# Loading and pre-normalizing the next pass's x tiles inside the current pass's down-projection loop of a hybrid decoder layer

## The chip, the cores and the metric

The kernel runs on all 8 cores of one Trainium2 chip, the same program on each, every core with its own sequence. The metric is the device time of the slowest core in microseconds (us). Five engines appear in the trace: PE (matrix multiply; its weight loads are shown as PEld), DVE (vector), ACT (scalar functions), POOL (the general engine, which also issues some DMAs) and SP (which only issues DMAs). Each engine runs its own list of instructions strictly in the order in which the program wrote them, and waits on semaphores where an operand comes from another engine or a DMA.

## What is computed

One decoder layer. Per core there are 2048 prompt rows and 128 sample rows of 1024 features. The parts of the reference that matter here:

```
mod = (silu(c) @ w_ada + b_ada);  sh1, sc1, g1, sh2, sc2, g2 = split(mod, 6)
h  = rmsnorm(x, norm_pre_mix) * (1 + sc1) + sh1          # pre-norm of the mixer
z  = h @ w_in;  zq, zf, zi, zg, zu, zv = split(z)
m  = concat(hgrn2(zq, zf, zi, zg), chunk_mlp(zu, zv)) @ w_out
x  = x + g1 * rmsnorm(m, norm_post_mix)
h2 = rmsnorm(x, norm_pre_ffn) * (1 + sc2) + sh2
f  = (silu(h2 @ w_gate) * (h2 @ w_up)) @ w_down          # w_down: 2816 x 1024
x  = x + g2 * rmsnorm(f, norm_post_ffn)                  # this is the output y
```

## The kernel before

The 17 tiles of 128 rows are worked in three passes of 6, 6 and 5 tiles (`PASS_TILES`); the last tile of the third pass is the sample tile. Every pass goes through the same stages: load of its x tiles into `xres`, pre-norm, the mixer's projections and recurrence, the out-projection with its post-norm, a second pre-norm, gate and up projections, and the down projection with its post-norm and the store of the result.

`Sched` records the program: each `S.op` or `S.dma` appends one instruction to one engine's list and, ahead of it, the waits that its buffers (`reads`, `writes`) ask for. So the order in which the Python code calls `S.op` is the order on each engine, and nothing is reordered later.

**Down projection (L955 to L966).** For each tile `li`, PE runs 44 matmuls (two halves of 22, L961) into two PSUM banks. `post_norm_res` (L886 to L908) follows: ACT squares both halves (L891), DVE adds and scales the sums (L894, L896), POOL takes the power -0.5 (L898), DVE scales each half with the gate row into `ftmp` (L903), POOL adds it to `xres` (L906). Then SP stores the tile from `xres` to `yp` (L966). PE goes on with the next tile's 44 matmuls without waiting for any of this, since the next banks are free.

**Head of a pass (L558 to L566).** SP loads the pass's x tiles into the same `xres` slots (L560), each after the store from that slot has landed. POOL issues three weight loads into `warena`, the region that held `w_down`: `wz_i` (L562, 1 MB), `wz_v` (L563, 1 MB) and `wo_sb` (L564, 2 MB). `pre_norm` over all tiles follows: ACT squares every tile (L458), then there is one DVE scale (L460) and one POOL power (L462) for all of them, and per tile DVE scales x into one of two `xsr` slots (L471), PE transposes it in 8 blocks (L482), DVE multiplies with `Gpre` into `ftmp` (L500) and POOL adds the shift into `aT` (L504). The first matmuls of the mixer are the `wz_i` products (L579), which read `aT` tile by tile and `wz_i`.

PSUM banks come from a ring (`next_bank(6)`), two for a tile in both `pre_norm` and the down projection; `ftmp` and `xsr` are rings of two.

Of the kernel before, what the change touches and what calls it, by code (L numbers as in the profile page):

```python
# [148 lines left out]
def bc(ap, dims):  # L149
    return bass.AP(ap.tensor, ap.offset, [ap.ap[0]] + [list(d) for d in dims])  # L150
# [5 lines left out]
def build_nc(debug=False):  # L156
# [15 lines left out]
    with ExitStack() as es:  # L172
        S = Sched(nc, es)
        T = lambda name, shape, dt: es.enter_context(nc.sbuf_tensor(name, shape, dt))

        xres = T("xres", [128, NTL, D], F32);          b_x = [Buf("x%d" % i) for i in range(NTL)]
# [24 lines left out]
        Gpre = T("Gpre", [128, 8, 17], F32); Gpf = T("Gpf", [128, 8, 17], F32)  # L201
# [87 lines left out]
        def actT(j, c0, n):  # L289
            return arena[:, j * TBMAX + c0: j * TBMAX + c0 + n]  # L290
# [6 lines left out]
        def wd_sb(j):  # L297
            return warena[:, j * D:(j + 1) * D]
# [7 lines left out]
        def next_bank(n=2):  # L306
            k = mmring[0] % n
            mmring[0] += 1
            return k
# [12 lines left out]
                                             in_=bc(ident[0:16, 0:16], [[1, 16], [0, 8]])), reads=[b_c], writes=[b_c])  # L322
        S.op("pool", lambda e: e.tensor_copy(out=Rep8[:].rearrange("p (j i) -> p j i", i=8),
                                             in_=bc(ident[0:8, 0:8], [[0, 16], [1, 8]])), reads=[b_c], writes=[b_c])
# [43 lines left out]
        for half in range(2):  # L368
            S.op("dve", lambda e, half=half: e.tensor_tensor(
                out=modT[:, half * 24:(half + 1) * 24, :], in0=ps[6 + half][:, 0:408].rearrange("p (j s) -> p j s", s=17),  # L370
# [21 lines left out]
        for (Gf, Gb) in ((G1f, G1bc), (G2f, G2bc)):  # L392
            for smp in range(2):
                for half in range(2):
                    bank = 6 + half
                    for cc in range(4):
# [3 lines left out]
                        else:  # L400
                            fn = lambda e, Lo, Gf=Gf, c=c: e.tensor_copy(out=Lo.rearrange("p (j i) -> p j i", i=8),
                                                                        in_=bc(Gf[:, c, 1:17], [[1, 16], [0, 8]]))
                        bcast_block(fn, None, None, bank, cc * 128, extra_reads=[b_G])
                    S.op("act", lambda e, Gb=Gb, smp=smp, half=half, bank=bank: e.activation(
                        out=Gb[:, smp, half * 512:(half + 1) * 512], in_=ps[bank][:, :], func=AF.Copy), reads=[b_ps[bank]], writes=[b_Gbc])
# [6 lines left out]
        for h in range(4):  # L412
# [4 lines left out]
                                            in_=bc(bsbc[:, 0, 0, 0:8], [[128, 4], [0, 16], [1, 8]])), reads=[b_Gbc], writes=[b_Gbc])  # L417

        S.dma("sp", lambda e: e.dma_start(out=wsraw, in_=wspat.rearrange("h t s -> t h s")), writes=[b_wsraw])
        for h in range(4):  # L420
# [6 lines left out]
                                            in_=bc(xsr[0:8, 0, 512:520], [[128, 4], [0, 16], [1, 8]])), reads=[b_wtmp], writes=[b_xsr[1]])  # L427
# [7 lines left out]
        xp_t = xp.rearrange("(n p) d -> n p d", p=128)  # L435
# [84 lines left out]
        def wq_issue(upto):  # L520
            while wq_issued[0] <= min(upto, len(WQ) - 1):
                k = wq_issued[0]
                wq_issued[0] += 1
                src_v, col0 = WQ[k]
                r = k % 4
                S.dma("pool", lambda e, r=r, src_v=src_v, col0=col0: e.dma_start(out=wring[:, r], in_=src_v[:, :, col0:col0 + 128]),  # L526
                      writes=[b_wring[r]])
# [16 lines left out]
                     reads=[b_wring[r]] + [b_aT[t] for t in tl], writes=[b_ps[bank]], signal=(kc == 7))  # L544

        PASS_TILES = [6, 6, 5]
        for pas in range(3):
            ntile = PASS_TILES[pas]
            tiles = list(range(ntile))
            sflags = [False] * ntile  # L550
            if pas == 2:
                sflags[4] = True
                groups = [(0, 512, [0, 1, 2, 3], False), (512, 128, [4], True)]
            else:
                groups = [(0, 512, [0, 1, 2, 3], False), (512, 256, [4, 5], False)]
            gtile0 = pas * 6

            for li in tiles:  # L558
                src = xs if sflags[li] else xp_t[gtile0 + li]
                S.dma("sp", lambda e, li=li, src=src: e.dma_start(out=xres[:, li, :], in_=src), writes=[b_x[li]])  # L560
            gd = list(b_wd) + (b_ada if pas == 0 else [])
            S.dma("pool", lambda e: e.dma_start(out=wz_i.rearrange("p (k n) -> p k n", k=8), in_=win_v[:, :, 1024:1536]), writes=[b_wzi] + gd)  # L562
            S.dma("pool", lambda e: e.dma_start(out=wz_v.rearrange("p (k n) -> p k n", k=8), in_=win_v[:, :, 2560:3072]), writes=[b_wzv])  # L563
            S.dma("pool", lambda e: e.dma_start(out=wo_sb.rearrange("p (k n) -> p k n", k=8), in_=wout_v), writes=[b_wo])  # L564
            wq_issue(wq_pos[0] + 3)
            pre_norm(tiles, sflags, Gpre, 0)  # L566

            first_mix = [True]

# [16 lines left out]
            for h in range(4):  # L586
                rq = wring_load(win_v, h * 128)
                rf = wring_load(win_v, 512 + h * 128)
                for gi, grp in enumerate(groups):
# [25 lines left out]
                    if is_s:  # L615
# [3 lines left out]
                        out=PL[:, pl0:pl0 + nch, h], in_=bc(Pb[ti][:, csz - 1:csz], [[csz, nch]])), reads=[b_Pb[ti]], writes=[b_PL])  # L619
# [8 lines left out]
            for h in range(4):  # L628
                rg = wring_load(win_v, 1536 + h * 128)
                for gi, grp in enumerate(groups):  # L630
# [3 lines left out]
                    if gi == len(groups) - 1:  # L634
# [5 lines left out]
                        out=sg2[:, h * TB + c0:h * TB + c0 + n], in0=thb[ti][:, 0:n], scalar=1.0, in1=ps[bg][:, 0:n], op0=ALU.add, op1=ALU.mult),  # L640
# [289 lines left out]
            for j in range(NJ):  # L930
                rg = wring_load(wg_v, j * 128)
                ru = wring_load(wu_v, j * 128)
                for gi, grp in enumerate(groups):
# [6 lines left out]
                    if gi == len(groups) - 1:  # L940
                        wq_done()
                        S.dma("pool", lambda e, j=j: e.dma_start(out=wd_sb(j), in_=w_down[j * 128:(j + 1) * 128, :]),
                              writes=[b_wd[j]] + ([b_wzi, b_wzv, b_wo, b_uu] + b_vln + b_ada if j == 0 else []))
# [12 lines left out]
            for li in tiles:  # L956
                gi = li // 4
                banks = [next_bank(6), next_bank(6)]
                for half in range(2):
                    for j in range(NJ):  # L960
                        S.op("pe", lambda e, j=j, li=li, half=half, bank=banks[half]: e.matmul(  # L961
                            ps[bank][:, :], lhsT=actT(j, li * 128, 128), rhs=wd_sb(j)[:, half * 512:(half + 1) * 512],
                            start=(j == 0), stop=(j == NJ - 1)), reads=[b_act[j][gi], b_wd[j]], writes=[b_ps[banks[half]]], signal=(j == NJ - 1))
                post_norm_res(li, banks, G2bc, sflags[li])
                dst = ys if sflags[li] else yp_t[gtile0 + li]
                S.dma("sp", lambda e, li=li, dst=dst: e.dma_start(out=dst, in_=xres[:, li, :]), reads=[b_x[li]], final=True)  # L966

        S.emit()
    return nc
# [47 lines left out]
```

How the kernel before makes its waits and increments, by code:

```python
    def _need(self, eng, tk):  # L52
        if tk is None:
            return
        key, val = tk
        if key == eng:
            if eng == "pe":
                return
            if val > self.cnt[eng]:
                return
        w = self.waited[eng]
        if w.get(key, 0) >= val:
            return
        w[key] = val
        sem = self._sem(key)
        self.lists[eng].append(lambda e, sem=sem, val=val: e.wait_ge(sem, val))
# [9 lines left out]
    def op(self, eng, fn, reads=(), writes=(), signal=True):  # L76
        self._deps(eng, reads, writes)
        if signal:
            self.cnt[eng] += 1
            tk = (eng, self.cnt[eng])
            sem = self.sems[eng]
            self.lists[eng].append(lambda e, fn=fn, sem=sem: fn(e).then_inc(sem, 1))
        else:
            tk = (eng, self.cnt[eng] + 1)
            self.lists[eng].append(lambda e, fn=fn: fn(e))
        for b in reads:
            b.rd.append(tk)
        for b in writes:
            b.lw = tk
            b.rd = []
        return tk
# [1 line left out]
    def dma(self, eng, fn, reads=(), writes=(), final=False):  # L93
# [8 lines left out]
        if self.dcnt[k] > 0:  # L102
            self._need(eng, (k, self.dcnt[k]))
        self.dcnt[k] += 16
        tk = (k, self.dcnt[k])
        sem = self.dsems[k]
        self.lists[eng].append(lambda e, fn=fn, sem=sem: fn(e).then_inc(sem, 16))
        for b in reads:
            b.rd.append(tk)
```

## Time and profile before

| what | value |
|---|---|
| median of 2 runs | 1601.97 us (1598.84 to 1605.1) |
| the profiled execution's own time | 1600.85 us |
| its span on the slowest core (core 3) | 1599.3 us |
| spans of the 8 cores | 1581.5 to 1599.3 us |
| granted clock of PE, mean of the span | 0.829 to 0.838 |
| PE busy | 1036.2 us (65%) |
| DVE, POOL, ACT busy | 626.4, 531.4, 278.9 us |

The span runs from the first to the last instruction of the slowest core; the time lies 1.6 us above it. The granted clock is a share of full speed, 1.0 for 2.4 GHz and 0.5 for 1.2 GHz. The trace names an instruction by its line in the kernel, what it writes and what it reads; "idle before" is how long its engine stood still ahead of it, and the releaser is the event that ended the wait. Line numbers in the text are those of the kernel before; in the changed kernel everything behind L560 stands 13 lines later (L961 becomes L974, L903 becomes L916), the x load itself stands at L561.

### The profile page before, as it was taken

How to read it: one execution, taken by the hardware profiler on the slowest of the kernel's cores; microseconds unless marked ns; L12 is line 12 of the kernel's file. 1: busy time of each engine (PE TensorE's matmuls, PEld its weight loads, DVE VectorE, ACT ScalarE, POOL GpSimd, SP SyncE). 2: the span in 40 equal slices, each digit the busy share in tenths (PEclk: the TensorE clock that was granted, in tenths of full speed). 3: DMA queues.
4: the chain of work that ended last, by engine and by line, in shares of the span. 5: the costliest groups of instructions: out<-in, count | busy, mean ns of one | idle time of the engine just before them, and what ended most of it. 6: DMA issues, size and time to landing. Idle time of an engine off the chain costs nothing.

```text
span 1599.3 us, 18985 instructions; the slowest of 8 cores (1581.5 to 1599.3 us)
## 1 busy us (share of the span) xinstructions
PE 1036.2 (65%) x5760; PEld 570.7 (36%) x5760; DVE 626.4 (39%) x1025; ACT 278.9 (17%) x577; POOL 531.4 (33%) x618
## 2 busy tenths in 40 slices
PE   1116757657588885477565589888366534688797
PEld 0115423423355432333432355443233421344343
DVE  0003492644533311373654533311262664443221
ACT  0002322112211111232111211111131121311111
POOL 2121452114633323343213734423343202453323
PEclk9999888567799998688556899999688555789999
DMA  8999046000199923737000099951946060079961
GB/s 147 126 126 137 1 46 60 1 0 1 20 131 131 130 52 97 141 33 74 1 0 1 1 115 130 132 73 57 200 46 67 7 171 20 7 81 126 132 78 61
DMA packets 254421, 118.29 MB, mean 74 GB/s; under 512 B 189921, under 2 KB 238177, under 8 KB 254322
## 3 DMA queue, kind: packets, MB, share of 16 engines
q0 software_dynamic: 231024, 89.67, 50.2%
q1 hardware_dynamic: 23298, 27.40, 5.3%
q8 instruction: 49, 0.80, 0.2%
q14 instruction: 50, 0.41, 0.1%
HBM read 192.81 MB, written 13.89 MB: 129 GB/s over the span
## 4 chain that ended last, share of the span: by engine, by line
PE 42%; DMA 22%; DVE 13%; issue 12%; POOL 8%; ACT 4%; DVEq 0%; POOLq 0%; ACTq 0%; SPq 0%
PE ps L542 17%; PE ps L961 10%; DMA wring<-w_gate 7%; DMA warena<-w_ada 6%; DMA wring<-w_up 3%; PE ps L805 3%; POOL aT L504 2%; POOL xres L906 2%; PE ps L776 2%; PE ps L579 2%; PE ps L761 2%; PE ps L389 2%; DVE arena L613 1%; DMA o_ss<-xsr 1%; DMA xres<-xp 1%
## 5 line engine op out<-in xcount | busy, mean ns | idle before, releaser
L542 PE MATMUL ps<-aT,wring 128*128 128x512 bf16 (+2 forms) x2880 | 498.4, 333 | 122.5 <-DMA wring<-w_gate 30.5
L542 PEld LDWEIGHTS ps<-aT,wring 128*128 128x128 bf16 x2880 | 266.0, 101 | 355.3 <-issue 199.1
L961 PE MATMUL ps<-warena,arena 128*128 128x512 bf16 x748 | 166.9, 386 | 9.2 <-DMA warena<-w_down 8.7
L947 DVE SCALAR_TENSOR_TENSOR ftmp<-ftmp,ps 128x512 f32<-128x512 f32 (+2 forms) x132 | 70.2, 532 | 222.0 <-ACT ftmp L945 219.7
L482 PE MATMUL ps<-ident,xsr 128*128 128x128 f32 x272 | 51.5, 358 | 131.8 <-DVE xsr L471 131.6
L526 POOL DMA_DIRECT2D wring<-w_gate x66 | 58.8, 891 | 234.6 <-PE ps L542 234.6
L945 ACT ACTIVATE ftmp<-ps 128x512 f32<-128x512 f32 (+2 forms) x132 | 62.5, 473 | 385.2 <-PE ps L542 366.7
L961 PEld LDWEIGHTS ps<-warena,arena 128*128 128x128 bf16 x748 | 74.1, 99 | 101.1 <-issue 16.6
L906 POOL TENSOR_TENSOR xres<-ftmp,xres 128x512 f32<-128x512 f32 x68 | 86.0, 1265 | 41.6 <-DVE ftmp L903 36.7
L482 PEld LDWEIGHTS ps<-ident,xsr 128*128 128x128 f32 x272 | 43.9, 189 | 140.6 <-issue 140.6
L953 DVE SCALAR_TENSOR_TENSOR arena<-ftmp,ps 128x512 bf16<-128x512 f32 (+2 forms) x132 | 70.3, 533 | 36.8 <-PE ps L542 24.6
L504 POOL TENSOR_TENSOR aT<-ftmp,modT 128x512 bf16<-128x512 f32 x68 | 76.0, 1133 | 24.7 <-DVE ftmp L500 19.9
L891 ACT ACTIVATE junk<-ps 128x512 bf16<-128x512 f32 x68 | 40.6, 597 | 224.1 <-PE ps L961 155.5
L365 PE MATMUL ps<-scT,warena 128*128 128x17 bf16 x384 | 13.9, 176 | 95.9 <-DMA warena<-w_ada 95.9
L894 DVE TENSOR_TENSOR rstd<-ssq 128x1 f32<-128x1 f32 x34 | 13.7, 403 | 158.9 <-ACT junk L891 158.8
L765 POOL TENSOR_TENSOR st<-st,nhalf 128x4 f32<-128x4 f32 x17 | 17.2, 1009 | 175.0 <-DVE st L763 175.0
L898 POOL TENSOR_TENSOR rstd<-rstd,nhalf 128x1 f32<-128x1 f32 x34 | 18.7, 549 | 142.3 <-DVE rstd L896 142.3
L526 POOL DMA_DIRECT2D wring<-w_up x66 | 58.6, 888 | 12.0 <-PE ps L542 11.6
L620 DVE RECIPROCAL arena<-arena 128x512 f32<-128x512 f32 (+2 forms) x24 | 58.1, 2420 | 3.9 <-DVE arena L613 3.6
L526 POOL DMA_DIRECT2D wring<-w_in x48 | 43.5, 910 | 46.6 <-PE ps L542 46.0
L805 PE MATMUL ps<-warena,aT 128*128 128x512 bf16 x136 | 49.1, 526 | 3.4 <-ACT arena L811 2.5
L359 POOL DMA_DIRECT2D warena<-w_ada x24 | 21.2, 884 | 90.0 <-PE ps L365 89.7
(159 smaller groups left out, 1276.3 us busy)
## 6 DMA issues: line engine op xcount, KB each, us to landing
wring<-w_gate POOLq DMA_DIRECT2D x66, 256.0 KB, 6.3
wring<-w_up POOLq DMA_DIRECT2D x66, 256.0 KB, 7.2
warena<-w_down POOLq DMA_DIRECT2D x66, 256.0 KB, 7.7
warena<-w_ada POOLq DMA_DIRECT2D x24, 512.0 KB, 7.6
wring<-w_in POOLq DMA_DIRECT2D x48, 256.0 KB, 5.2
xres<-xp SPq DMA_DIRECT2D x16, 512.0 KB, 11.6
yp<-xres SPq DMA_DIRECT2D x16, 512.0 KB, 2.6
warena<-w_in POOLq DMA_DIRECT2D x6, 1024.0 KB, 20.7
```

The costliest lines, as they stand in the source:

```text
L482: S.op("pe", lambda e, r=r, c=c, cc=cc, bank=bank: e.transpose(out=ps[bank][:, cc * 128:(cc + 1) * 128], in_=xsr[:, r, c * 128:(c + 1) * 1 ...
L504: S.op("pool", lambda e, half=half, k=k, li=li, s_ap=s_ap, pat=pat, kw=kw, opat=opat, okw=okw: e.tensor_tensor(out=aT[:, half * 4:half * 4 ...
L526: S.dma("pool", lambda e, r=r, src_v=src_v, col0=col0: e.dma_start(out=wring[:, r], in_=src_v[:, :, col0:col0 + 128]), writes=[b_wring[r]])
L542: S.op("pe", lambda e, kc=kc: e.matmul(ps[bank][:, 0:n], lhsT=wring[:, r, kc, :], rhs=aT[:, kc, c0:c0 + n], start=(kc == 0), stop=(kc == 7 ...
L620: S.op("dve", lambda e, ti=ti, n=n: e.reciprocal(out=Pinv[ti][:, 0:n], in_=Pb[ti][:, 0:n]), reads=[b_Pb[ti]], writes=[b_Pi[ti]])
L805: S.op("pe", lambda e, kc=kc, li=li, bank=bank: e.matmul(ps[bank][:, :], lhsT=aT[:, kc, li * 128:(li + 1) * 128], rhs=wz_v[:, kc * 512:(kc ...
L891: S.op("act", lambda e, half=half, col=col: e.activation(out=junk[:, half * 512:(half + 1) * 512], in_=ps[banks[half]][:, :], func=AF.Squa ...
L906: S.op("pool", lambda e, half=half, k=k, li=li: e.tensor_tensor(out=xres[:, li, half * 512:(half + 1) * 512], in0=ftmp[:, k, :], in1=xres[ ...
L945: S.op("act", lambda e, bg=bg, k=k, n=n: e.activation(out=ftmp[:, k, 0:n], in_=ps[bg][:, 0:n], func=AF.Tanh, scale=0.5), reads=[b_ps[bg]], ...
L947: S.op("dve", lambda e, bg=bg, k=k, n=n: e.scalar_tensor_tensor(out=ftmp2[:, k, 0:n], in0=ftmp[:, k, 0:n], scalar=1.0, in1=ps[bg][:, 0:n], ...
L953: S.op("dve", lambda e, bu=bu, k=k, n=n, j=j, c0=c0: e.scalar_tensor_tensor(out=actT(j, c0, n), in0=ftmp2[:, k, 0:n], scalar=0.5, in1=ps[b ...
L961: S.op("pe", lambda e, j=j, li=li, half=half, bank=banks[half]: e.matmul(ps[bank][:, :], lhsT=actT(j, li * 128, 128), rhs=wd_sb(j)[:, half ...
```

## The change

The x load is put in a function `load_x`, and the tables of a pass in `pass_info`. In the down-projection loop of the first two passes, after the store of tile `li`, SP is now given the load of the next pass's tile `li`, and after that `pre_norm` is called for the next pass's tile `li - 1` alone. At the head of the next pass, tiles already loaded or normalized are skipped. Between the first and the second pass the loop normalizes tiles 0 to 4 of six, and tile 5 (loaded in the loop) is left to the head; between the second and the third pass it normalizes all five.

```diff
+        def load_x(p, li):
+            nt, fl, gr, g0 = pass_info(p)
+            src = xs if fl[li] else xp_t[g0 + li]
+            S.dma("sp", lambda e, li=li, src=src: e.dma_start(out=xres[:, li, :], in_=src), writes=[b_x[li]])
...
             for li in tiles:
-                src = xs if sflags[li] else xp_t[gtile0 + li]
-                S.dma("sp", lambda e, li=li, src=src: e.dma_start(out=xres[:, li, :], in_=src), writes=[b_x[li]])
+                if li not in preloaded[pas]:
+                    load_x(pas, li)
...
-            pre_norm(tiles, sflags, Gpre, 0)
+            rest = [li for li in tiles if li not in prenormed[pas]]
+            if rest:
+                pre_norm(rest, [sflags[li] for li in rest], Gpre, 0)
...
                 S.dma("sp", lambda e, li=li, dst=dst: e.dma_start(out=dst, in_=xres[:, li, :]), reads=[b_x[li]], final=True)
+                if pas < 2:
+                    nnt, nfl, _g, _g0 = pass_info(pas + 1)
+                    if li < nnt:
+                        load_x(pas + 1, li)
+                        preloaded[pas + 1].add(li)
+                    if li >= 1 and (li - 1) < nnt:
+                        pre_norm([li - 1], [nfl[li - 1]], Gpre, 0)
+                        prenormed[pas + 1].add(li - 1)
```

PE's list at the end of the first pass, before: the down projection of six tiles, the 48 transposes of the next pass's pre-norm, the `wz_i` products.

```order
L961 MATMUL ps<-warena,arena 128x512 x264
L482 MATMUL ps<-ident,xsr 128x128 x48
L579 MATMUL ps<-warena,aT 128x512 x48
```

The same place in the changed kernel:

```order
L974 MATMUL ps<-warena,arena 128x512 x88
L482 MATMUL ps<-ident,xsr 128x128 x8
L974 MATMUL ps<-warena,arena 128x512 x44
L482 MATMUL ps<-ident,xsr 128x128 x8
L974 MATMUL ps<-warena,arena 128x512 x44
L482 MATMUL ps<-ident,xsr 128x128 x8
L974 MATMUL ps<-warena,arena 128x512 x44
L482 MATMUL ps<-ident,xsr 128x128 x8
L974 MATMUL ps<-warena,arena 128x512 x44
L482 MATMUL ps<-ident,xsr 128x128 x16
L592 MATMUL ps<-warena,aT 128x512 x48
```

Eight transposes now stand between the 44 matmuls of one tile and those of the next, from the second tile on; the last 16 are those of tiles 4 and 5. Between the second and the third pass the list is the same but for the last two rows, which have 8 transposes and 40 products.

POOL's list in the changed kernel, from the last two tiles of the first pass's down projection to the head of the second pass:

```order
L911 TENSOR_TENSOR rstd<-rstd,nhalf 128x1
L919 TENSOR_TENSOR xres<-ftmp,xres 128x512 x2
L462 TENSOR_TENSOR rstd<-rstd,nhalf 128x1
L504 TENSOR_TENSOR aT<-ftmp,modT 128x4x128 x2
L573 DMA warena<-w_in 128x8x512
L574 DMA warena<-w_in 128x8x512
L575 DMA warena<-w_out 128x8x1024
L462 TENSOR_TENSOR rstd<-rstd,nhalf 128x1
L504 TENSOR_TENSOR aT<-ftmp,modT 128x4x128 x2
```

The pre-norm's power (L462) of one tile stands behind the two additions (L919) of the next tile's post-norm, and the load of `wz_i` (L573) behind the pre-norm of tile 4. DVE's list has the same form, for one tile of the loop:

```order
L907 TENSOR_TENSOR rstd<-ssq 128x1
L909 TENSOR_SCALAR rstd<-rstd 128x1
L916 SCALAR_TENSOR_TENSOR ftmp<-ps,rstd,G2bc 128x512 x2
L460 TENSOR_SCALAR rstd<-ssq 128x1
L471 TENSOR_SCALAR xsr<-xres,rstd 128x1024
L500 TENSOR_TENSOR ftmp<-ps,Gpre 128x512 x2
```

The post-norm of tile `li` (first three rows) comes first, the pre-norm of tile `li - 1` behind it; before, the last three rows stood behind the post-norms of all six tiles.

## Rows read from the trace of the kernel before

**Rows 1.** Busy time by stretch: us, PE, PEld, DVE, ACT, POOL, clock, DMA share, GB/s.
```profile
540.00:624.00 84.00, 77.55 (x373) 36.68 (x371) 16.53 (x35) 11.24 (x30) 24.68 (x27) 0.96 0.45 74
624.00:669.00 45.00, 8.93 (x49) 7.69 (x50) 13.25 (x22) 7.24 (x14) 17.64 (x17) 0.63 0.90 175
1112.50:1152.60 40.10, 8.14 (x40) 7.33 (x41) 10.98 (x18) 6.43 (x12) 14.94 (x14) 0.59 0.87 168
```

**Rows 2.** Timeline, last tiles of the first pass: start, duration, engine, instruction, idle before.
```profile
567.95 55.56 PE L961 MATMUL ps<-warena,arena 128*128 128x512 bf16 x243 [4.15 <-DMA warena<-w_down]
...
581.91 47.77 SPq L966 DMA_DIRECT2D yp<-xres  x6
...
623.66 0.60 ACT L891 ACTIVATE junk<-ps 128x512 bf16<-128x512 f32 x1 [4.06 <-PE ps L961]
...
625.01 0.55 POOL L898 TENSOR_TENSOR rstd<-rstd,nhalf 128x1 f32<-128x1 f32 x1 [5.21 <-DVE rstd L896]
625.66 1.41 DVE L903 SCALAR_TENSOR_TENSOR ftmp<-ps,rstd,G2bc 128x512 f32<-128x512 f32 x2 [0.80 <-POOL rstd L898]
626.62 2.67 POOL L906 TENSOR_TENSOR xres<-ftmp,xres 128x512 f32<-128x512 f32 x2 [1.06 <-DVE ftmp L903]
```

**Rows 3.** Chain of waits behind the first pass's end: start, duration, what.
```profile
629.36 3.83 DMA yp<-xres
633.31 18.20 DMA xres<-xp
```

**Rows 4.** Timeline, head of the second pass.
```profile
629.80 0.96 POOL L562 DMA_DIRECT2D warena<-w_in  x1 [0.52 <-issue]
...
634.26 1.06 ACT L458 ACTIVATE junk<-xres 128x1024 bf16<-128x1024 f32 x1 [9.92 <-DMA xres<-xp]
...
655.69 3.65 PE L482 MATMUL ps<-ident,xsr 128*128 128x128 f32 x16 [32.19 <-DVE xsr L471]
656.95 0.69 DVE L500 TENSOR_TENSOR ftmp<-ps,Gpre 128x512 f32<-128x512 f32 x1 [0.85 <-PE ps L482]
657.79 14.27 POOL L504 TENSOR_TENSOR aT<-ftmp,modT 128x512 bf16<-128x512 f32 x12 [3.21 <-DVE ftmp L500]
...
661.00 0.84 DVE L471 TENSOR_SCALAR xsr<-xres,rstd 128x1024 f32<-128x1024 f32 x1
...
664.46 1.06 PE L482 MATMUL ps<-ident,xsr 128*128 128x128 f32 x8 [1.40 <-DVE xsr L471]
...
666.92 1.94 PE L482 MATMUL ps<-ident,xsr 128*128 128x128 f32 x8 [1.40 <-DVE xsr L471]
...
668.65 12.65 PE L579 MATMUL ps<-warena,aT 128*128 128x512 bf16 x48
```

**Rows 5.** Timeline, end of the second pass and head of the third.
```profile
1084.83 27.57 PE L961 MATMUL ps<-warena,arena 128*128 128x512 bf16 x127
...
1152.61 7.66 PE L579 MATMUL ps<-warena,aT 128*128 128x512 bf16 x31
```

**Rows 6.** Line L562, load of `wz_i`: its instructions, and us to landing.
```profile
L562 POOL DMA_DIRECT2D warena<-w_in x3: 920/955/964, 124.4 to 1118.7; - x3
...
DMA to landing us min/median/max: 9.6/20.3/21.0
```

**Rows 7.** The same of lines L560 (x loads) and L966 (stores).
```profile
L560 SPq DMA_DIRECT2D xres<-xp x16: 328/498/733, 13.2 to 1120.5; - x16
...
DMA to landing us min/median/max: 4.3/11.7/18.2
...
L966 SPq DMA_DIRECT2D yp<-xres x16: 332/332/344, 581.9 to 1586.8; - x16
...
DMA to landing us min/median/max: 2.6/2.6/3.9
```

**Rows 8.** Timeline of PE's weight loads after a wait.
```profile
573.45 0.15 PEld L961 LDWEIGHTS ps<-warena,arena 128*128 128x128 bf16 x1 [0.28 <-issue]
573.87 49.14 PEld L961 LDWEIGHTS ps<-warena,arena 128*128 128x128 bf16 x228 [0.28 <-issue]
```

**Rows 9.** Short stretches of PE: us, busy (x), granted clock, DMA share, GB/s.
```profile
568.00:570.00 2.00, 2.00 (x5) 0.50 0.00 0
574.00:576.00 2.00, 2.00 (x11) 1.00 0.00 0
656.00:658.00 2.00, 2.00 (x11) 0.50 1.10 174
660.00:662.00 2.00, 0.71 (x8) 1.00 1.11 165
```

More of the change, by code:

```diff
@@ L546, in build_nc, with pass_info @@
         PASS_TILES = [6, 6, 5]
+        def pass_info(p):
+            nt = PASS_TILES[p]
+            fl = [False] * nt
+            if p == 2:
+                fl[4] = True
+                gr = [(0, 512, [0, 1, 2, 3], False), (512, 128, [4], True)]
+            else:
+                gr = [(0, 512, [0, 1, 2, 3], False), (512, 256, [4, 5], False)]
+            return nt, fl, gr, p * 6
+        def load_x(p, li):
+            nt, fl, gr, g0 = pass_info(p)
+            src = xs if fl[li] else xp_t[g0 + li]
+            S.dma("sp", lambda e, li=li, src=src: e.dma_start(out=xres[:, li, :], in_=src), writes=[b_x[li]])
+        preloaded = {p: set() for p in range(4)}
+        prenormed = {p: set() for p in range(4)}
         for pas in range(3):
-            ntile = PASS_TILES[pas]
+            ntile, sflags, groups, gtile0 = pass_info(pas)
             tiles = list(range(ntile))
[L550 to L556, printed above, removed]
             for li in tiles:
-                src = xs if sflags[li] else xp_t[gtile0 + li]
-                S.dma("sp", lambda e, li=li, src=src: e.dma_start(out=xres[:, li, :], in_=src), writes=[b_x[li]])
+                if li not in preloaded[pas]:
+                    load_x(pas, li)
             gd = list(b_wd) + (b_ada if pas == 0 else [])
```

## The prediction, made before the changed kernel was run

> **What bounds the kernel now.** I read the busy time by stretch first, to see which engine fills the stage that is changed. In the down projection of the first pass PE is busy 77.6 of 84.0 us at a granted clock of 0.96; in the 45.0 us behind it only 8.9 us, and at the next pass's end 8.1 of 40.1 us [rows 1]. So the tail is PE's, and the head of a pass is a wait. The timeline then shows what each of them waits for. In the tail PE runs 243 matmuls in 55.56 us without a break, to 623.51 [rows 2], while ACT, DVE and POOL do the post-norm beside it and nobody waits for them. At the head, the chain of waits names the last store (3.83 us), then the six x loads (18.20 us) [rows 3], then squares, scale, transposes, until the `wz_i` products start at 668.65 [rows 4]. So the first head takes 668.65 - 623.51 = 45.1 us. The second takes 1152.61 - (1084.83 + 27.57) = 40.2 us [rows 5]. Together 85.3 us are what the change can win from.
>
> The `wz_i` load is a second wait hidden in the first head: issued at 629.80, with 21.0 us as the longest landing of that line [rows 4, 6], it lands near 650.8, only just ahead of the last x.
>
> **What the change adds in the tail.** PE's list is in order, so the 8 transposes of tile `li - 1` stand between the matmuls of tile `li` and those of tile `li + 1`, and PE must wait there until `xsr` is written. That write stands on DVE and POOL behind the post-norm of tile `li`, which itself can begin only when PE has finished tile `li`. So the post-norm, which cost nothing, comes onto PE's path. From PE's end at 623.51: ACT's square begins at 623.66, and the chain over POOL's power and DVE's scaling ends with POOL's two additions at 626.62 + 2.67 = 629.29, 5.8 us later [rows 2]. Then comes the pre-norm's power, 0.55 us as the one of the same shape [rows 2], and DVE's scale of x, 0.84 us [rows 4]; three hand-overs of about 0.1 us each (from the power's end at 625.56 to DVE's start at 625.66 it is 0.1). That is 7.5 us of idle PE. ACT's square of x (1.06 us [rows 4]) runs beside it and is done before POOL is free.
>
> Is x there in time? The store is issued 5.85 us behind PE's end (629.36 [rows 3]); it lands in 2.6 us and the load in 4.3 us, the shortest of each line, taken because neither has company in the tail [rows 7]. That is 12.8 us behind the end of its own tile, and tile `li`'s matmuls take 9.5 us of it, so x is there 3.3 us into the 7.5 us wait; with the square and DVE's small scale it needs less than the POOL additions leave. With the median of the x loads, 11.7 us [rows 7], the first stall of each tail is some 5 us longer, and the later ones not, because the stalls themselves give the next load time.
>
> The transposes take 1.06 us at the full clock or 1.94 us at half [rows 4]; after 7.5 us of idle I take 1.94.
>
> Then the clock. After a wait of 4.15 us PE went on at 0.50, one matmul each 0.43 us, from 567.95 to 573.87 [rows 2, 8, 9]; the other 229 of the 243 took 0.217 us each. So 14 matmuls lost 0.21 us each, 2.9 us. The new idle is longer than that one, and I take the same 5.9 us at half clock, of which the transposes fill 1.94: 9 matmuls remain slow, 2.0 us lost. I count the transposes as bringing the clock back, since it rose from 0.50 to 1.00 between 656 and 662 while PE ran nothing else [rows 9]. The Trainium skill, "TensorE: Matmul & The Clock Gate", Part 4: PE-mode transpose, says instead that the full clock does not come on for transposes. By that rule all 14 matmuls would be slow, 0.9 us more per tile and 7 us more in the sum; the trace does not agree with it here.
>
> So one stall costs 7.5 + 1.9 + 2.0 = 11.4 us. There are four in each tail that PE would otherwise run through (behind tiles 1 to 4; the fifth stands at the head): 8 x 11.4 = **91 us lost**.
>
> **What the change wins at the heads.** At the second head (no tile left over) the last transposes start 7.5 us after PE's end; the first four take 1.0, DVE's multiply 0.69 and POOL's two additions 14.27 / 12 = 1.2 each [rows 4]; so POOL gets to the `wz_i` load at 11.6 us, where before it got there at 629.80 - 623.51 = 6.3. Its queue has been lengthened by the whole pre-norm of the last tile. The load then lands in 9.6 us, the shortest of the line, which is the first pass's, without x loads beside it [rows 6]: 21.2 us in all, against 40.2, 19.0 won. At the first head tile 5 is left. Its store and load give x at 12.8 us; its power waits behind the three weight loads of 0.96 us or a little less [rows 4], to about 15 us; with scale and transposes it is done at 18. So `wz_i` decides again, at 21.2; I take 22 for the overlap with that x load: 45.1 - 22 = 23.1 won. Sum **42 us won**. The Trainium skill, "DMA: Bandwidth & Descriptors", Anatomy of one DMA, gives a fixed 2.0 us and a rate for such a load, from which I estimate 4.4 us for 1 MB; the two heads would be 10 us shorter together and the time 1642. No load of `wz_i` in this trace comes near it, so I don't use it.
>
> The products at the heads restart after idle as before. The 48 took 12.65 us [rows 4], 2.2 more than at 0.217 each, and the 31 of the second head 7.66 [rows 5], 0.9 more. If both lose 2.9 as above, that is 2.7 us.
>
> SP's added loads displace nothing: SP had only the stores there [rows 2]. The same number of DVE, ACT and POOL instructions runs, but for a few small ones per tile that lie in PE's wait.
>
> **Sum.** 91 - 42 + 3 = +52 us. On the profiled execution's own 1600.85 us that is **1652 us**; the median shown, 1601.97, lies 1 us above it. About 2%, 32 us, is what a measurement of this kernel can tell from no change: up to 1570 or from 1634 on.
>
> **Bounds.** A stall costs at least 7.2 (no hand-overs) + 1.06 + 0.9 (the loss of the 31 products) = 9.2, or 73 us; at most 7.5 + 1.9 + 2.9 = 12.3, or 99. The heads win at least 19 us, if `wz_i` takes its 21.0 us again, and at most about 52, if it lands in some 5 us. The ends are 73 - 52, about +22 (1622), and 99 - 19 + 3 = +83 (1684).
>
> **Rivals.**
> - *`wz_i` stays slow.* It takes 20.3 to 21.0 us as at both later heads [rows 6], because the weight loads behind it hold it up and not x. Against: the 9.6 us of the first pass had the same loads behind it. Then each head wins 11 us less: 1674. Chance 0.09.
> - *The clock does not come back within a tile.* With PE idle for 9 of 20 us, all 44 matmuls could run at half clock: 44 x 0.21 = 9.2 lost instead of 2.0, 8 x 7.2 = 58 more: 1710. Against: after the 4.15 us wait it was back at 1.00 by 574 [rows 9]. Chance 0.05.
> - *Light stalls.* Transposes at full clock, at most a microsecond lost on the clock, `wz_i` a few microseconds under 9.6: near 1628. Chance 0.09.
> - *Not slower: the post-norm does not hold up the transposes.* The place is DVE's and POOL's lists in the tail. If the pre-norm of tile `li - 1` ran there ahead of the post-norm of tile `li`, it would wait for x alone: ready 12.8 + about 2.9 = 15.7 us behind the end of tile `li - 1`, while PE's next transposes are due after the previous stall, 1.06 and 9.5; the stall settles at 2.6 us, 8 x (2.6 + 1.1) = 29 lost, heads 5 us shorter each, so 52 won and 3 lost: 1581. It decides from the point where one stall with all it brings is under 42 / 8 = 5.3 us. For it: x is there early enough. Against: both lists have the post-norm first. Chance 0.03.
>
> That the loads or norms are not moved at all is excluded by the lists of PE and SP; the most that can be said is that tile 5 of the second pass stays at its head, which is counted.
>
> **How the numbers follow.** The forecast, 1636 to 1668 with 1652 as likeliest, has 0.72; the rivals 0.09, 0.05, 0.09, 0.03; 0.02 is left for what I don't see. From 1628 to 1680 lie the forecast, most of the slow `wz_i` and half of the light stalls, over 0.8. Slower by over 2%: 0.72 + 0.09 + 0.05 and a little of the light case, 0.88; within 2%: 0.11; faster by over 2%: 0.01.
>
> **What would show it.** In the changed trace: PE idle of about 7.5 us before the transposes at four places in each tail, released by DVE's write of `xsr`; POOL's additions of the post-norm (L919) ending just ahead of the pre-norm's power; some 9 to 14 slow matmuls behind each; tails of about 130 us from the first pass's gate and up projections on where 84 stood [rows 1]; the `wz_i` products starting 21 to 22 us after the last down-projection matmul. It is wrong if PE's idle is under 5 us per tile, if its releaser is a DMA, or if the heads stay above 35 us.

## The result, and the profile after

| | before | after |
|---|---|---|
| median | 1602.33 us (10 runs) | 1654.64 us (11 runs) |
| ratio, 95% interval | | 1.0335 [1.0302, 1.0369] |
| span of the profiled execution, slowest core | 1599.3 us (core 3) | 1652.9 us (core 5) |
| granted clock, mean by core | 0.829 to 0.838 | 0.818 to 0.826 |

The change makes the kernel 3.35% slower, 52 us; 1652 was forecast. The ratio leaves out one of the 11 runs after, 1703 us, in which the cores of one die ran slower at a lower clock. Busy time by stretch (columns as in [rows 1]) shows the four places. In the changed kernel these are first tail, first head, second tail, second head; a tail is counted here from the first matmul behind the last wait for `w_down`:

```profile
573.40:669.92 96.52, 66.65 (x275) 31.86 (x275) 17.50 (x36) 12.17 (x30) 25.77 (x27) 0.82 0.15 55
669.92:693.35 23.43, 3.88 (x17) 3.17 (x17) 6.21 (x12) 2.99 (x6) 11.53 (x13) 0.55 0.50 96
1087.08:1181.90 94.82, 65.30 (x275) 31.43 (x275) 17.50 (x36) 12.17 (x30) 25.78 (x27) 0.84 0.16 56
1181.90:1208.00 26.10, 1.94 (x10) 1.60 (x9) 3.92 (x8) 1.84 (x4) 8.97 (x10) 0.54 0.62 117
```

The first tail took 55.56 us in one unbroken row before [rows 2]; now it takes 96.5, of which PE is busy 66.7. The heads took 45.1 and 40.2 us [rows 2, 4, 5] and take 23.4 and 26.1. Since the slowest core is another one in each profile, the same stretches of all 8 cores, from the first and last matmul of each:

| mean of 8 cores, us | before | after | difference |
|---|---|---|---|
| up to the first tail | 567.4 | 569.3 | +1.9 |
| first tail | 54.7 | 97.1 | +42.4 |
| first head | 43.5 | 22.7 | -20.8 |
| from the first head's end to the second tail | 387.5 | 390.2 | +2.7 |
| second tail | 54.7 | 97.0 | +42.3 |
| second head | 38.3 | 24.4 | -13.9 |

The tails lose 84.7 us and the heads win back 34.7. That is +50.0 of the 52; the program between them is the same and moves by 2 to 3 us at a time.

PE's timeline in the first tail and head of the changed kernel (start, duration, engine, instruction, idle before it and what ended it) is what answers to [rows 2] and [rows 4]:

```profile
573.40 16.14 PE L974 MATMUL ps<-warena,arena 128*128 128x512 bf16 x67 [4.42 <-DMA warena<-w_down]
597.18 1.94 PE L482 MATMUL ps<-ident,xsr 128*128 128x128 f32 x8 [7.64 <-DVE xsr L471]
598.92 10.40 PE L974 MATMUL ps<-warena,arena 128*128 128x512 bf16 x44
616.72 1.94 PE L482 MATMUL ps<-ident,xsr 128*128 128x128 f32 x8 [7.41 <-DVE xsr L471]
618.45 10.87 PE L974 MATMUL ps<-warena,arena 128*128 128x512 bf16 x44
...
658.70 11.22 PE L974 MATMUL ps<-warena,arena 128*128 128x512 bf16 x44
677.32 1.94 PE L482 MATMUL ps<-ident,xsr 128*128 128x128 f32 x8 [7.40 <-DVE xsr L471]
686.69 1.94 PE L482 MATMUL ps<-ident,xsr 128*128 128x128 f32 x8 [7.43 <-DVE xsr L471]
693.35 11.80 PE L592 MATMUL ps<-warena,aT 128*128 128x512 bf16 x48 [4.72 <-DMA warena<-w_in]
```

Behind every tile from the second on, PE stands for 7.4 us ahead of 8 transposes, and DVE's write of `xsr` ends it. One such wait on the other engines, from PE's end at 609.3 to its start at 616.72:

```profile
609.47 0.60 ACT L904 ACTIVATE junk<-ps 128x512 bf16<-128x512 f32 x1 [4.06 <-PE ps L974]
...
610.25 1.06 ACT L458 ACTIVATE junk<-xres 128x1024 bf16<-128x1024 f32 x1
...
611.47 1.41 DVE L916 SCALAR_TENSOR_TENSOR ftmp<-ps,rstd,G2bc 128x512 f32<-128x512 f32 x2 [0.80 <-POOL rstd L911]
612.43 2.67 POOL L919 TENSOR_TENSOR xres<-ftmp,xres 128x512 f32<-128x512 f32 x2 [1.06 <-DVE ftmp L916]
612.80 0.14 DVE L460 TENSOR_SCALAR rstd<-ssq 128x1 f32<-128x1 f32 x1
615.05 0.55 POOL L462 TENSOR_TENSOR rstd<-rstd,nhalf 128x1 f32<-128x1 f32 x1
615.71 0.75 DVE L471 TENSOR_SCALAR xsr<-xres,rstd 128x1024 f32<-128x1024 f32 x1 [2.77 <-POOL rstd L462]
```

ACT squares x (L458) with no wait for a DMA: x is there. DVE's small scale is done at 612.94. Then the pre-norm's power waits, with no idle of POOL ahead of it, until POOL has done the two additions of the post-norm (L919, to 615.10). The short stretches of PE (us, busy, granted clock, DMA share, GB/s) show the clock behind the wait:

```profile
618.00:620.00 2.00, 2.00 (x8) 0.50 0.55 164
620.00:622.00 2.00, 2.00 (x8) 0.78 0.24 98
622.00:624.00 2.00, 2.00 (x11) 1.00 0.03 8
```

It is at half clock (1.2 GHz) when the matmuls go on and back at 2.4 GHz within 3 us.

### The profile page after: what moved, and what is told of

The parts are those of the page before. It is cut to its first block, busy times and chain, and to the rows that moved or that the text cites. A ratio compares the mean times of both kernels' runs of the same rounds, so it can differ in the third digit from the quotient of the medians.

```text
span 1652.9 us, 18983 instructions; the slowest of 8 cores (1627.2 to 1652.9 us)
## 1 busy us (share of the span) xinstructions
PE 1047.6 (63%) x5760; PEld 578.7 (35%) x5760; DVE 628.1 (38%) x1034; ACT 279.0 (17%) x577; POOL 532.9 (32%) x627
## 4 chain that ended last, share of the span: by engine, by line
PE 42%; DMA 18%; DVE 14%; issue 12%; POOL 9%; ACT 4%; DVEq 1%; POOLq 0%; ACTq 0%; SPq 0%
PE ps L542 17%; PE ps L974 10%; DMA wring<-w_gate 7%; DMA warena<-w_ada 6%; POOL xres L919 3%; PE ps L818 3%; PE ps L592 2%; PE ps L789 2%; PE ps L774 2%; PE ps L482 2%; POOL aT L504 2%; PE ps L389 2%; DVE arena L626 1%; DMA warena<-w_in 1%; DMA wring<-w_up 1%
## 5 line engine op out<-in xcount | busy, mean ns | idle before, releaser
L542 PE MATMUL ps<-aT,wring 128*128 128x512 bf16 (+2 forms) x2880 | 491.0, 330 | 134.6 <-DMA wring<-w_gate 36.8
L974 PE MATMUL ps<-warena,arena 128*128 128x512 bf16 x748 | 175.1, 397 | 8.6 <-DMA warena<-w_down 8.1
L482 PE MATMUL ps<-ident,xsr 128*128 128x128 f32 x272 | 58.8, 392 | 142.2 <-DVE xsr L471 142.2
L482 PEld LDWEIGHTS ps<-ident,xsr 128*128 128x128 f32 x272 | 49.1, 207 | 154.2 <-issue 154.2
L919 POOL TENSOR_TENSOR xres<-ftmp,xres 128x512 f32<-128x512 f32 x68 | 86.0, 1264 | 40.9 <-DVE ftmp L916 36.0
L966 DVE SCALAR_TENSOR_TENSOR arena<-ftmp,ps 128x512 bf16<-128x512 f32 (+2 forms) x132 | 70.3, 533 | 37.0 <-PE ps L542 25.0
L365 PE MATMUL ps<-scT,warena 128*128 128x17 bf16 x384 | 13.9, 176 | 93.8 <-DMA warena<-w_ada 93.3
L526 POOL DMA_DIRECT2D wring<-w_up x66 | 58.6, 888 | 12.0 <-PE ps L542 11.6
L852 PE MATMUL ps<-wsT,warena 128*128 128x128 bf16 x68 | 9.9, 298 | 63.8 <-DVE warena L846 55.6
```

The source lines that it names most:

```text
L482: S.op("pe", lambda e, r=r, c=c, cc=cc, bank=bank: e.transpose(out=ps[bank][:, cc * 128:(cc + 1) * 128], in_=xsr[:, r, c * 128:(c + 1) * 1 ...
L542: S.op("pe", lambda e, kc=kc: e.matmul(ps[bank][:, 0:n], lhsT=wring[:, r, kc, :], rhs=aT[:, kc, c0:c0 + n], start=(kc == 0), stop=(kc == 7 ...
L919: S.op("pool", lambda e, half=half, k=k, li=li: e.tensor_tensor(out=xres[:, li, half * 512:(half + 1) * 512], in0=ftmp[:, k, :], in1=xres[ ...
L966: S.op("dve", lambda e, bu=bu, k=k, n=n, j=j, c0=c0: e.scalar_tensor_tensor(out=actT(j, c0, n), in0=ftmp2[:, k, 0:n], scalar=0.5, in1=ps[b ...
```

## The experiments

All ratios are to the kernel before, measured on the same chip (1601 to 1619 us, by chip); the change stands at 1.0335.

**The order on DVE and POOL, or x itself?** Two kernels separate the post-norm chain from the x load. The first (`lag2_post_first`) moves the pre-norm one tile later and leaves the order:

```diff
-                    if li >= 1 and (li - 1) < nnt:
-                        pre_norm([li - 1], [nfl[li - 1]], Gpre, 0)
+                    if li >= 2 and (li - 2) < nnt:
+                        pre_norm([li - 2], [nfl[li - 2]], Gpre, 0)
```

> Pre-norm and transposes of a tile move one tile later (tile li-2 behind tile li), the post-norm of tile li still first on ACT, DVE and POOL; x then has a whole tile more to arrive. Theory (order on DVE and POOL): the stall stays 7.4 us, there are 3 in each tail instead of 4; 6 x 10.6 instead of 8 x 10.6 us, heads as long: about 1633. Rival (the x load arrives too late for the transposes): the stall nearly vanishes, about 1575.

Measured: 1.0205 [1.017, 1.024], 1635 us. PE's timeline of this kernel:

```profile
606.18 1.94 PE L482 MATMUL ps<-ident,xsr 128*128 128x128 f32 x8 [7.41 <-DVE xsr L471]
607.91 11.46 PE L974 MATMUL ps<-warena,arena 128*128 128x512 bf16 x44
626.78 1.94 PE L482 MATMUL ps<-ident,xsr 128*128 128x128 f32 x8 [7.41 <-DVE xsr L471]
```

With x a tile earlier the wait is the same 7.41 us; only there are six of them instead of eight. So x was not what PE waited for, and the price of a stall follows: (1.0335 - 1.0205) x 1602 = 21 us for two, 10.4 each; the two intervals leave 6 to 14. The tails themselves are 10.1 us shorter each, mean of 8 cores (87.0 and 86.9 us against 97.1 and 97.0). The second (`swap_lag1`) leaves the tile and swaps the order:

```diff
+                pre_norm([li - 1], ...)          # if there is a next pass and li >= 1
                 post_norm_res(li, banks, G2bc, sflags[li])
                 ...                              # store, load_x
-                pre_norm([li - 1], ...)
```

> In the tail the pre-norm of tile li-1 is written ahead of the post-norm of tile li on ACT, DVE and POOL; PE's list is that of the changed kernel. Theory (PE waits for the post-norm chain that stands ahead on DVE and POOL, 7.4 us): the wait is no longer that chain, but x is next: the store of a tile now also waits for the transposes and multiplies ahead of its post-norm, so x of tile li-1 lands some 13.6 us and xsr is ready some 16.5 us behind those transposes' start point, while PE is due again after 11.2; the stall falls to about 5.3 us and its releaser's own wait becomes the x load. Time about 1640. The recorded rival's own figure, with a stall of 2.6 us, was 1581. If the order on DVE and POOL is not what holds PE: stall 7.4 us as before, 1654.

Measured: 1.0328 [1.0298, 1.0358], no better than the change. The stalls are shorter about as expected, 3.3 to 6.0 us on the profiled core and 4.6 to 6.2 on the six cores that kept the full clock between stalls; the tails take 88.9 and 89.9 us instead of 97.1 and 97.0, mean of 8 cores. In this kernel's timeline the x load has taken the post-norm's place:

```profile
605.19 1.06 ACT L458 ACTIVATE junk<-xres 128x1024 bf16<-128x1024 f32 x1 [15.09 <-DMA xres<-xp]
...
607.40 0.76 DVE L471 TENSOR_SCALAR xsr<-xres,rstd 128x1024 f32<-128x1024 f32 x1 [0.80 <-POOL rstd L462]
608.41 1.94 PE L482 MATMUL ps<-ident,xsr 128*128 128x128 f32 x8 [5.82 <-DVE xsr L471]
...
683.18 1.06 ACT L458 ACTIVATE junk<-xres 128x1024 bf16<-128x1024 f32 x1 [21.28 <-DMA xres<-xp]
...
686.30 1.94 PE L482 MATMUL ps<-ident,xsr 128*128 128x128 f32 x8 [21.96 <-DVE xsr L471]
```

The miss is at the head, which the expectation left unchanged. The last tile's post-norm is now late too, so its store and x load meet the three weight loads, and PE waits 21.96 us for the left-over tile. The heads grow from 22.7 to 30.4 us and from 24.4 to 29.1, mean of 8 cores: 12.4 us lost against 15.3 won in the tails. The time is that of the slowest core, and there even the 2.9 us do not show: in the second tail of the profiled core three of the four groups of 44 matmuls behind a stall took 12.3 to 13.0 us, at a granted clock of 0.81 (last section). At lag 1 there are two waits in series, and taking away one of them uncovers the other.

**Both at once** (`swap_lag2`). Pre-norm of tile `li - 2` ahead of the post-norm of tile `li`:

```diff
+                pre_norm([li - 2], ...)          # if there is a next pass and li >= 2
                 post_norm_res(li, banks, G2bc, sflags[li])
                 ...                              # store, load_x
-                pre_norm([li - 1], ...)
```

> The pre-norm of tile li-2 is written ahead of the post-norm of tile li, its transposes behind the matmuls of tile li. Theory (PE must find xsr written when it comes to the transposes, which asks both for the order on DVE and POOL and for an x that is there a tile earlier): no stall in the tail, 3 times 8 transposes at 1.06 us in each, heads of some 23 and 18.6 us instead of 45.1 and 40.2: about 1567. If stalls of any kind stay at 7 us: about 1610.

Measured: 0.9796 [0.976, 0.9833], which is 33 us under the kernel before, where 35 were expected. PE's timeline:

```profile
607.89 1.04 PE L482 MATMUL ps<-ident,xsr 128*128 128x128 f32 x8
608.76 9.66 PE L974 MATMUL ps<-warena,arena 128*128 128x512 bf16 x44
618.26 1.04 PE L482 MATMUL ps<-ident,xsr 128*128 128x128 f32 x8
```

No idle, transposes and matmuls at the full clock. So the work that the change moves into the tail costs 0.87 us per tile there (from 607.89 to 608.76; the tails take 57.3 and 57.4 us, mean of 8 cores, against 54.7, for three tiles), if its producers are a tile ahead on every engine; all the rest of the change's loss was waiting and its clock.

**The loads alone** (`loads_only`). The change without the `pre_norm` call in the tail:

```diff
-                    if li >= 1 and (li - 1) < nnt:
-                        pre_norm([li - 1], [nfl[li - 1]], Gpre, 0)
-                        prenormed[pas + 1].add(li - 1)
```

> Only the loads of the next pass's x tiles stay in the tail; the whole pre-norm stands at the head again. Theory (the loss is the transposes' wait in the tail, the loads cost nothing): tails as in the kernel before; at the first head the last x lands some 12.8 us behind PE's end and the wz_i products start some 30 us behind it instead of 45.1, at the second some 22 instead of 40.2; 33 us won, about 1569. Rival (the loads between the stores disturb the tail): the tails are longer and the time stays near 1650.

Measured: 0.9848 [0.9828, 0.9868], 24 us won where 33 were expected. The first tail is unbroken again (54.03 us for 243 matmuls), so the loads disturb nothing:

```profile
571.59 54.03 PE L974 MATMUL ps<-warena,arena 128*128 128x512 bf16 x243 [4.71 <-DMA warena<-w_down]
645.97 3.65 PE L482 MATMUL ps<-ident,xsr 128*128 128x128 f32 x16 [20.35 <-DVE xsr L471]
...
658.92 12.66 PE L592 MATMUL ps<-warena,aT 128*128 128x512 bf16 x48
```

The first head takes 658.92 - 625.62 = 33.3 us, 3 more than I reckoned, because the last tile's x lands beside the weight loads: 7.3 us from its issue to its first use, where the x loads in the tails of the changed kernel land in 3.1 to 4.7. Over the 8 cores the heads take 35.0 and 21.4 us against 43.5 and 38.3 before, so the 8 us that are missing are lost at the first head. This part of the change is a win; the other part turned it into a loss.

**The clock's share.** Dummy work, whose result nobody reads, ahead of the transposes in the 8 waits. First 30 matmuls (`fill_matmuls`):

```diff
+                    for i in range(30):          # pas < 2 and 1 <= li <= 4, ahead of post_norm_res
+                        S.op("pe", lambda e: e.matmul(ps[7][:, :], lhsT=identb[:], rhs=wd_sb(0)[:, 0:512], start=True, stop=True), ...)
```

> The changed kernel with 30 matmuls of 128x512 whose result nobody reads put on PE ahead of the transposes in each of the 8 in-tail waits; they fill about 6.5 of the 7.4 us. Theory (the matmuls behind a stall are slow because the clock fell in the idle): the clock stays at 1.0, the transposes take 1.06 instead of 1.94 us and the next 44 matmuls 9.55 instead of 10.4 to 11.2: 8 x 2.2 = 18 us less, about 1636, the wait for xsr shrinking to about 1 us. Rival (they are slow for another reason, such as traffic of DVE and POOL): 1654 or a little more.

Measured: 1.0212 [1.0178, 1.0246], 1635.5 us. The timeline of PE in one of the waits:

```profile
604.94 6.64 PE L979 MATMUL ps<-warena,identb 128*128 128x512 bf16 x30
612.52 1.06 PE L482 MATMUL ps<-ident,xsr 128*128 128x128 f32 x8 [0.94 <-DVE xsr L471]
613.42 9.66 PE L974 MATMUL ps<-warena,arena 128*128 128x512 bf16 x44
```

Useless work in the gap makes the kernel 20 us faster. Transposes take 1.06 us instead of 1.94 and the 44 matmuls 9.66 instead of 10.4 to 11.2: that is the clock's share of the loss. Then fp32 transposes of a constant in their place, 40 (`fill_transposes`) and, in a second kernel, 64 (`fill_transposes_64`):

```diff
+                    for i in range(40):          # 64 in the second kernel
+                        S.op("pe", lambda e: e.transpose(out=ps[7][:, 0:128], in_=ident[:], identity=ident[:]), ...)
```

> As the kernel with filling matmuls, with 40 fp32 transposes of a constant in each wait instead. Reading of the trace (transposes bring or hold the full clock): 40 x 0.133 = 5.3 us at 1.0, next matmuls fast: about 1637. The rule of the Trainium skill, TensorE: Matmul & The Clock Gate, Part 4: PE-mode transpose, that the full clock does not come on for transposes: 40 x 0.243 = 9.7 us at 0.5, 2.3 us more than the wait, and the matmuls behind at least as slow as now: 1654 + 18 = 1672 or more.

Measured with 40: 1.0276 [1.0236, 1.0315], between the two expectations. As a time it decides nothing, since in six of the eight waits of the profiled core the 40 ran at the full clock in 4.53 us (5.42 and 5.43 in the other two, at 0.81) and left some 3 us of idle, behind which in most of them the clock had fallen again (short stretches of PE in that kernel: idle, matmuls behind it, and a later tile):

```profile
588.90:592.10 3.20, 0.00 (x0) 1.00 0.29 116
...
593.20:595.20 2.00, 2.00 (x6) 0.50 0.51 119
...
636.40:638.40 2.00, 2.00 (x9) 0.81 0.00 0
```

> As fill_transposes with 64 instead of 40, so that the wait is filled to its end (40 took 4.5 us at the full clock, so 64 take 7.2). Idle alone drops the clock: it stays at full, the 44 matmuls behind take some 9.7 us, about 18 us less than the changed kernel, ratio 1.021 as with filling matmuls. Transposes do not hold the clock: the matmuls behind begin at half clock in spite of no idle, 10.4 to 11.5 us per tile, ratio 1.03 or more.

Measured with 64: 1.0224 [1.0175, 1.0274], as with filling matmuls. PE's timeline, and its clock over the transposes and over the matmuls behind them:

```profile
593.82 7.15 PE L979 MATMUL ps<-ident 128*128 128x128 f32 x64
601.67 1.06 PE L482 MATMUL ps<-ident,xsr 128*128 128x128 f32 x8 [0.70 <-DVE xsr L471]
602.78 9.44 PE L974 MATMUL ps<-warena,arena 128*128 128x512 bf16 x43
```

```profile
593.90:600.90 7.00, 7.00 (x65) 1.00 0.27 87
602.80:612.00 9.20, 9.20 (x43) 1.00 0.17 59
```

More than 7 us of nothing but transposes held the full clock, and the matmuls behind them ran at it. So it is the idle that lowers the clock here. The Trainium skill, "TensorE: Matmul & The Clock Gate", Part 4: PE-mode transpose, has it that the full clock does not come on for transposes; for fp32 transposes these rows, like [rows 9], show the opposite.

**The head's own terms.** First (`wz_before_prenorm`), all three weight loads written ahead of the last in-tail pre-norm on POOL, instead of behind it:

```diff
                 post_norm_res(li, banks, G2bc, sflags[li])
+                if pas < 2 and li == ntile - 1:
+                    load_wz(pas + 1)             # wz_i, wz_v, wo_sb; no longer at the head
                 ...                              # store, load_x, pre_norm([li - 1])
```

> The changed kernel with the loads of wz_i, wz_v and wo written ahead of the last in-tail pre-norm on POOL instead of behind it. Theory (the head waits for wz_i, whose issue waits behind that pre-norm): wz_i is issued some 6 instead of 11.6 us behind PE's end, the heads are 3 to 5 us shorter each: about 1646. Rival (its landing is bound by the traffic and not by its issue): 1654.

Measured: 1.0318 [1.0265, 1.0371]; too wide to tell 1646 from 1654. Then `wz_i` alone (`wzi_first`):

```diff
+                if pas < 2 and li == ntile - 1:
+                    load_wzi(pas + 1)            # wz_v and wo_sb stay at the head
```

> The changed kernel with the load of wz_i alone written ahead of the last in-tail pre-norm on POOL. Theory (the second head waits for wz_i, and its issue for that pre-norm): second head 5 to 8 us shorter, first head 1 to 3 us shorter, since there the transposes of the left-over tile come next: some 8 us, ratio to the kernel before about 1.028. Rival (its landing is bound by other traffic): 1.0335 as the change.

Measured: 1.0311 [1.027, 1.0353], undecided as a time. The timeline decides it in part. Its second head is 1214.12 - 1193.07 = 21.1 us against 26.1 of the change, 5 less; its first head is 23.3 against 23.4, where the left-over tile's transposes now come last. Over the 8 cores it is 18.1 against 24.4 and 22.6 against 22.7. So at the second head the issue behind the pre-norm was paid for, at the first it was hidden.

**A version that wins more?** The first try (`head_short`) is `swap_lag2` with the three weight loads right behind the last tile's matmuls, and at the head the `wz_i` products of the normalized tiles ahead of the left-over transposes:

```diff
+                if pas < 2 and li == ntile - 1:
+                    load_wz(pas + 1)             # then pre_norm([li - 2]), post_norm_res, store, load_x
...
+                for li in ready:
+                    vtok_tile(li)                # the wz_i products of one tile
+                for i, li in enumerate(rest):
+                    hold()                       # transposes and what follows them, of one left-over tile
+                    ...
+                    vtok_tile(li)
```

> swap_lag2 with, besides, the wz loads written on POOL right behind the last tile's matmuls, ahead of its post-norm, and at the head the products of the tiles that are already normalized ahead of the transposes of the one or two that are left. Theory (with the stalls gone the heads wait for wz_i alone): wz_i lands some 10 us behind PE's end, the products start there, and the head's products end some 24 and 20 us behind PE's end where it was 57.8 and 49.8 before: about 1545. Rival (the heads wait for the last tile's x instead): about 1560.

Measured: 0.9814 [0.9788, 0.984], no better than `swap_lag2`. SP and ACT in this kernel's timeline show the last tile's store, its x load, and its first use:

```profile
652.44 0.34 SPq L1008 DMA_DIRECT2D yp<-xres  x1
...
661.40 0.33 SPq L567 DMA_DIRECT2D xres<-xp  x1
...
671.50 1.06 ACT L458 ACTIVATE junk<-xres 128x1024 bf16<-128x1024 f32 x1 [10.87 <-DMA xres<-xp]
```

The store takes 9.0 us and the load 10.1, where in the tails of the changed kernel they land in 2.6 to 3.0 and 3.1 to 4.7: the 4 MB of weights issued early are in the way. The last version (`head_short2`) loads only `wz_i` early, and the others once that x is there; besides, a tile's scale stays ahead of the post-norm and its multiplies and additions go behind it:

```diff
-                    load_wz(pas + 1)
+                    load_wzi(pas + 1)
...
+                        load_wzv_wo()            # behind the power of the pass's last pre-norm on POOL
```

> As head_short, but only the wz_i load is written behind the last tile's matmuls; those of wz_v and wo come behind the power of the pass's last pre-norm on POOL, that is once the last x has landed; and a tile's multiplies and additions of the pre-norm stand behind the post-norm, its scale ahead of it. Theory (head_short lost its win because 4 MB of weights, issued early, held up the last tile's store and x load, and because POOL's weight loads stood ahead of a pre-norm's power): the last x lands some 14 us behind PE's end instead of some 33, the wz_i products end some 25 and 20 us behind PE's end instead of 57.8 and 49.8 in the kernel before: about 56 us under the kernel before, ratio 0.965. Rival (the head is bound by the weight loads whatever their order, which then come later): as head_short, ratio 0.98.

Measured: 0.9771 [0.9742, 0.98], 37 us under the kernel before, but 56 were expected. It is the lowest ratio of all, though its interval overlaps that of `swap_lag2`; from PE's end to the end of the products its heads take 34.4 and 27.4 us, mean of 8 cores, against 38.1 and 30.1 there. PE's timeline of the first head:

```profile
634.96 1.04 PE L484 MATMUL ps<-ident,xsr 128*128 128x128 f32 x8
648.94 9.13 PE L602 MATMUL ps<-warena,aT 128*128 128x512 bf16 x32 [12.94 <-DMA warena<-w_in]
...
667.82 3.57 PE L602 MATMUL ps<-warena,aT 128*128 128x512 bf16 x8 [3.06 <-POOL aT L506]
```

From PE's last down-projection matmul at 635.0 to the end of the products at 671.4 it takes 36 us (57.8 before), not 25: `wz_i` lands 14 us behind PE's end and not 10, and each left-over tile makes PE wait 3.06 us for its own POOL additions. The store beside the early `wz_i` still takes 6.9 us; the x load, issued when `wz_i` has landed, takes 3.3.

## Why the prediction was right, point by point

- *The stall.* Forecast 7.5 us of idle, four per tail, released by DVE's write of `xsr`, with POOL's additions just ahead of the power. The trace shows 7.30 to 7.64, seven of the eight within 0.2 us of 7.4, and that order. `lag2_post_first` shows that the order of the lists makes it, not x.
- *x in time.* Right: ACT's square needs no DMA wait but in the first stall of a tail, where DVE's scale behind it still ends 2.0 and 0.9 us before POOL is free.
- *Transposes at half clock.* 1.94 us, as taken.
- *The clock.* Forecast 2.0 us lost on the 44 matmuls behind a stall. They took 10.40 to 11.23 us on the profiled core against 9.66 at the full clock: 0.7 to 1.6, which is the loss of 3 to 8 slow matmuls and not of 9. The mechanism was right, its size a little too large; by `fill_matmuls` the clock costs some 20 us in all, transposes included. A stall with all it brings cost 84.7 / 8 = 10.6 us, not 11.4, so the tails lost 85 and not 91.
- *The heads.* 42 us were to be won, 35 were. This is the term that was mis-sized, in two parts. First, it was reckoned from the heads of the slowest core before, 45.1 and 40.2 us; the mean of the 8 cores is 43.5 and 38.3, 3.5 less together. Second, the heads after were to take 22 and 21.2 us and take 22.7 and 24.4. POOL issued the `wz_i` load 12.5 us behind PE's end (forecast 11.6), and on the profiled core the load landed in 10.8 and 13.5 us (mean of 8 cores: 9.9 and 11.6) and not in 9.6, the shortest of [rows 6]. That line (its three loads, and us to landing) in the changed kernel, and what POOL and SP issue at its two heads:

```profile
L573 POOL DMA_DIRECT2D warena<-w_in x3: 917/955/964, 122.4 to 1194.4; - x3
...
DMA to landing us min/median/max: 8.6/10.8/13.5
...
682.38 0.96 POOL L573 DMA_DIRECT2D warena<-w_in  x1 [0.73 <-issue]
...
1191.38 0.93 SPq L231 DMA_DIRECT2D xsr<-s  x2
1192.46 5.26 SPq L231 DMA_DIRECT2D xres<-s  x2
1194.39 0.95 POOL L573 DMA_DIRECT2D warena<-w_in  x1 [0.70 <-issue]
```

  The 8.6 is the first pass's. At the second head SP issues four loads of 256 KB from `s` beside `wz_i`; in the kernel before they came only from 1152.98 on, behind that head. They may be what makes the second landing the longer one; no run tests it.
- *The products at the heads.* Forecast 2.7 us lost. Mean of 8 cores, the 48 take 12.8 us instead of 11.4 and the 40 take 10.4 instead of 9.4: 2.5.
- *The sum.* 84.7 - 34.7 + 2.5 is +52.5, and +52 was forecast, because the tails lost 6 us less and the heads won 7 us less than forecast. That these two cancel is luck; what each term is made of was not.
- *The rivals.* The slow `wz_i`, the clock that does not come back and the light stalls did not come. The one that was not slower had a fault in its working: it let the stall settle at 2.6 us when x alone holds up the pre-norm, but swapping the order also delays the post-norm, its store and the next x, and the stall settles near 5 (`swap_lag1`). It also let the heads get 5 us shorter each; there they got 7.7 and 4.7 longer.

What stays open is what sets `wz_i`'s landing: over the 8 cores of the changed kernel it is 8.3 to 11.6 us at the first head and 9.4 to 13.8 at the second.

## What to carry to other kernels

On an engine that runs in order, work moved into a dense stretch costs what its producers' queues are behind, not what it takes itself: here 0.87 us of transposes brought 7.4 us of idle, because POOL and DVE had the current tile's chain ahead of the next tile's. Move the producers a whole step ahead on every queue, and only then the consumer. And when a stage's head waits for several transfers, order them by need: behind 4 MB of weights issued a few microseconds earlier, the last store and the x load that waits for it took 9.0 and 10.1 us instead of some 3 each (`head_short`).

## What the runs showed of the hardware that was not expected

Filling an idle PE with useless matmuls made the kernel 1.2% faster (1.0212 against 1.0335), and filling it with transposes did about the same (1.0224). In the kernel with 40 transposes the granted clock of the slowest core stood at 0.81 over whole tiles, as in the last row of its short stretches, with 9 matmuls in 2 us where 11 go at 1.00. The second tail of `swap_lag1` shows the same on its slowest core. The other profiles' tails that are shown here stand at 0.50 or 1.00. In both kernels it came to two cores of a die at a time: in these tails cores 4 and 5, where a group of 44 matmuls took 11.7 to 13.0 us, while in the kernel with 40 transposes cores 6 and 7 of the same die ran the group that core 5 ran in 12.40 us in 9.44 (43 recorded) and 9.66; from 1160 us on it came there to cores 2 and 3. The Trainium skill, "TensorE: Matmul & The Clock Gate", Part 1, describes such a state, 13/16 of the clock for a whole die once three of its cores run dense matmuls; these rows have the same value but on two cores of a die, and no run here was made to show its cause.
